# Token groups of 512, 512 and 256 in place of four of 320, in the gMLP stage and the two merges of an encoder trunk

### Which function is being tuned?

```python
h = rmsnorm(x, norm1_g[l])
z = jnp.einsum('bld,de->ble', h, w_in[l])                  # 1024 -> 9 x 1024 columns
u, v, q, i, z_f, z_b, g_o, g_a, g_b = split_cols(z)
ya = gmlp_branch(jax.nn.gelu(u), jax.nn.gelu(v), a_vnorm_g[l], a_spatial_w[l], a_spatial_b[l])
yb = hgrn2_branch(q, i, z_f, z_b, lbs[:, l], b_onorm_g[l], g_o)
m = (jax.nn.sigmoid(g_a) * jnp.einsum('bla,ad->bld', ya, w_branch_a[l])
     + jax.nn.sigmoid(g_b) * jnp.einsum('blc,cd->bld', yb, w_branch_b[l]))
x = x + jnp.einsum('bld,de->ble', m, w_out[l])
...
def gmlp_branch(u, v, vnorm_g, w_s, b_s):
    v = rmsnorm(v, vnorm_g)
    vc = v.reshape(Bn, n, A_CHUNK, A_GROUPS, A_GROUP_DIM)
    s = jnp.einsum('gts,bnsgc->bntgc', w_s, vc) + b_s.T[None, None, :, :, None]
    return u * s.reshape(Bn, L, D_A)
```

### What does the change do?

`WeightStream` gets a list of token slices. gMLP and both merges pass three slices (512, 512 and 256 tokens); the recurrence keeps four of 320. All counts of semaphores follow the number of groups, here 3 for a tile and 6 for a round of two tiles. The transposes of gMLP's v tiles come after the first group in place of the second, and the position mixing after the second in place of the third. In a merge's first round the branch product asks for all row pieces from the group on that ends beyond token 640, and ScalarE's sigmoids of that round stand after other pieces (3, 8 and 14 in place of 2, 6, 10 and 14).

```diff
@@ -42,6 +42,8 @@
 EPS = 1e-6
 PART = 320
 PARTS = T // PART
+EVEN = tuple(slice(i * PART, (i + 1) * PART) for i in range(PARTS))
+WIDE = (slice(0, 512), slice(512, 1024), slice(1024, T))
 LEVELS = 7
 TILE = 32
 INNER = 6
@@ -128,8 +130,10 @@
 
 
 
-    def __init__(self, st, per, first_tile=None):
+    def __init__(self, st, per, first_tile=None, cuts=EVEN):
         self.st, self.per = st, per
+        self.cuts, self.parts = cuts, len(cuts)
+        assert per * self.parts % 2 == 0
         self.prepared = int(first_tile is not None)
         ring = 2 if per % 2 == 0 else 3
         self.raw_slot = [t % 2 for t in range(per)]
@@ -167,7 +171,7 @@
         n = self.per * r + t - self.back(self.slot, t)
         turn = self.raw_slot.count(rs) * r + self.raw_slot[:t + 1].count(rs)
 
-        act.wait_ge(self.group_done, PARTS * (n + 1 + CREDIT))
+        act.wait_ge(self.group_done, self.parts * (n + 1 + CREDIT))
         act.wait_ge(self.loaded[rs], 16 * turn)
         nc.scalar.activation(self.hi[s][:], self.raw[rs][:], ACT.Copy).then_inc(self.hi_ready, 1)
 
@@ -180,13 +184,14 @@
 
     def multiply(self, nc, pe, r, t, part, x_hi, x_lo, rows=None):
 
-        g = PARTS * t + part
+        g = self.parts * t + part
         s, b = self.slot[t], g % 2
         if part == 0:
             pe.wait_ge(self.lo_ready, self.per * r + t + 1 + CREDIT)
 
-        pe.wait_ge(self.bank_free[b], PARTS // 2 * self.per * r + g // 2 + CREDIT)
-        out, c = self.out[b][:, 0:PART], slice(part * PART, (part + 1) * PART)
+        pe.wait_ge(self.bank_free[b], self.parts * self.per // 2 * r + g // 2 + CREDIT)
+        c = self.cuts[part]
+        out = self.out[b][:, 0:c.stop - c.start]
         for k in range(KC):
             if rows is not None:
                 rows.ready(pe, k + 1)
@@ -197,17 +202,17 @@
 
     def result(self, eng, r, t, part):
 
-        g = PARTS * t + part
-        eng.wait_ge(self.group_done, PARTS * self.per * r + g + 1 + PARTS * CREDIT)
-        return self.out[g % 2][:, 0:PART], self.bank_free[g % 2]
+        g, c = self.parts * t + part, self.cuts[part]
+        eng.wait_ge(self.group_done, self.parts * self.per * r + g + 1 + self.parts * CREDIT)
+        return self.out[g % 2][:, 0:c.stop - c.start], self.bank_free[g % 2]
 
     def moved(self, eng, r, t):
 
         for b in range(2):
-            eng.wait_ge(self.bank_free[b], PARTS // 2 * (self.per * r + t + 1) + CREDIT)
+            eng.wait_ge(self.bank_free[b], self.parts * self.per // 2 * r + (self.parts * (t + 1) + 1 - b) // 2 + CREDIT)
 
     def pe_credit(self, pe):
-        pe.sem_inc(self.group_done, PARTS * CREDIT)
+        pe.sem_inc(self.group_done, self.parts * CREDIT)
 
     def act_credit(self, act):
         act.sem_inc(self.hi_ready, CREDIT + self.prepared)
@@ -897,7 +902,7 @@
 
     PER, ROUNDS = 2, GROUPS // 2
     with Stage(nc, "gm") as st:
-        W = WeightStream(st, PER, C.first_tile)
+        W = WeightStream(st, PER, C.first_tile, WIDE)
         v = st.sb("v", [P, GROUPS, T])
         act_out = [st.sb(f"act_out{t}", [P, T]) for t in range(PER)]
         vn = [st.sb(f"vn{t}", [P, T]) for t in range(PER)]
@@ -933,15 +938,15 @@
 
         def pe_v_round(pe, r, first):
             for t in range(PER):
-                for part in range(PARTS):
+                for part in range(W.parts):
                     W.multiply(nc, pe, r, t, part, h_hi, h_lo)
-                    if part == 1 and not (first and t == 0):
+                    if part == 0 and not (first and t == 0):
                         pe_turn_v(pe, *((r, 0) if t == 1 else (r - 1, 1)))
 
         def act_move(act, r, t):
-            for part in range(PARTS):
+            for part, c in enumerate(W.cuts):
                 out, free = W.result(act, r, t, part)
-                nc.scalar.activation(act_out[t][:, part * PART:(part + 1) * PART], out,
+                nc.scalar.activation(act_out[t][:, c], out,
                                      ACT.Gelu_apprx_tanh).then_inc(free, 1)
 
         def act_v_round(act, r):
@@ -995,13 +1000,13 @@
             for t in range(PER):
                 n = PER * i + t
                 out, turned = bank_set(t)
-                for part in range(PARTS):
+                for part in range(W.parts):
                     W.multiply(nc, pe, ROUNDS + i, t, part, h_hi, h_lo)
                     if part == 0:
                         pe.wait_ge(ws_loaded[t], 16 * (i + 1))
                         pe.wait_ge(s["wsT_ready"], n - 1 + CREDIT)
                         nc.tensor.transpose(turned, ws[t][:], C.ident[:]).then_inc(s["ws_turned"], 1)
-                    if part == 2:
+                    if part == 1:
                         pe.wait_ge(s["wsT_ready"], n + 1 + CREDIT)
                         pe.wait_ge(s["vn_ready"], n + 1)
                         pe.wait_ge(s["mix_scaled"], n - 1 + CREDIT)
@@ -1170,25 +1175,25 @@
         def sp_tail(sp, r):
 
             if adds:
-                sp.wait_ge(s["added"], PARTS * (r + 1) + PARTS * CREDIT)
+                sp.wait_ge(s["added"], W.parts * (r + 1 + CREDIT))
             else:
                 W.moved(sp, r, BRANCH)
             sp.dma_start(m_out[bass.ds(r * P, P), :], m[:]).then_inc(s["m_stored"], 16)
 
         def sp_prev(sp, r):
             if adds:
-                sp.wait_ge(s["added"], PARTS * (r + CREDIT))
+                sp.wait_ge(s["added"], W.parts * (r + CREDIT))
                 st.stand(sp)
                 sp.dma_start(m_prev[:], m_in[bass.ds(r * P, P), :]).then_inc(s["m_prev_loaded"], 16)
 
         def act_gate(act, r, part):
             out, free = W.result(act, r, GATE, part)
-            nc.scalar.activation(sg[:, part * PART:(part + 1) * PART], out, ACT.Sigmoid).then_inc(free, 1)
+            nc.scalar.activation(sg[:, W.cuts[part]], out, ACT.Sigmoid).then_inc(free, 1)
 
         def act_round(act, r, last):
             W.split_hi(nc, act, r, BRANCH)
             W.moved(act, r - 1, BRANCH)
-            for part in range(PARTS):
+            for part in range(W.parts):
                 act_gate(act, r, part)
             if not last:
                 W.split_hi(nc, act, r + 1, GATE)
@@ -1198,13 +1203,12 @@
             dve.wait_ge(s["m_stored"], 16 * (r + CREDIT))
             if adds:
                 dve.wait_ge(s["m_prev_loaded"], 16 * (r + 1))
-            for part in range(PARTS):
-                c = slice(part * PART, (part + 1) * PART)
+            for part, c in enumerate(W.cuts):
                 out, free = W.result(dve, r, BRANCH, part)
                 nc.vector.tensor_tensor(m[:, c], out, sg[:, c], ALU.mult).then_inc(free, 1)
                 if adds:
-                    W_done = PARTS // 2 * (PER * r + BRANCH) + part // 2 + 1 + CREDIT
-                    dve.wait_ge(W.bank_free[(PARTS * BRANCH + part) % 2], W_done)
+                    g = W.parts * BRANCH + part
+                    dve.wait_ge(W.bank_free[g % 2], W.parts * PER // 2 * r + g // 2 + 1 + CREDIT)
                     nc.vector.tensor_tensor(m[:, c], m[:, c], m_prev[:, c], ALU.add).then_inc(s["added"], 1)
 
         with st.block() as block:
@@ -1230,7 +1234,7 @@
             def _(act):
                 W.act_credit(act)
 
-                gate_after = {len(rows.pieces) * (part + 1) // PARTS - 2: part for part in range(PARTS)}
+                gate_after = {len(rows.pieces) * (part + 1) // W.parts - 2: part for part in range(W.parts)}
                 for i in range(len(rows.pieces)):
                     rows.split_hi(nc, act, i)
                     if i == 1:
@@ -1259,12 +1263,12 @@
                 W.pe_credit(pe)
 
                 def pe_round(r, first):
-                    for part in range(PARTS):
+                    for part in range(W.parts):
                         W.multiply(nc, pe, r, GATE, part, h_hi, h_lo)
-                    for part in range(PARTS):
+                    for part, c in enumerate(W.cuts):
                         if first:
 
-                            rows.ready(pe, KC * (1 + 2 * part // PARTS))
+                            rows.ready(pe, KC * (1 + (c.stop > T // 2)))
                         W.multiply(nc, pe, r, BRANCH, part, y_hi, y_lo)
 
                 pe_round(0, True)
@@ -1273,7 +1277,7 @@
 
             @block.vector
             def _(dve):
-                dve.sem_inc(s["added"], PARTS * CREDIT)
+                dve.sem_inc(s["added"], W.parts * CREDIT)
                 rows.split_lo(dve, nc.vector, 1, rows.lo_odd)
                 rows.ready(dve)
                 with dve.Fori(0, KC) as r:
```

### Where does the old version spend its time?

How to read it: one execution, slowest core, us unless ns; L and a number is a source line. 1 busy time by engine, 2 the same in 40 slices (tenths; PEclk the granted TensorE clock), 3 DMA queues, 4 the chain that set the end, 5 groups by cost and what they waited for, 6 DMA issues and landing times. The chain is left out here.

```text
span 2602.3 us, 58453 instructions
## 1 busy us (share of the span) xinstructions
PE 2409.1 (93%) x25099; PEld 2231.3 (86%) x25099; DVE 1262.3 (49%) x1669; ACT 1026.4 (39%) x1478; POOL 400.7 (15%) x272
## 2 busy tenths in 40 slices
PE   4999999999999999999957997992999999999995
PEld 4999999999999999999947997882888888888884
DVE  4123320005557457457462111336677676666775
ACT  4222131113333333333323111222667666676674
POOL 2221131111111101111103110002211112112110
PEclk7999999999999999999978998995999999999998
DMA  3012242111101101101005232823787877878875
GB/s 122 26 36 81 82 128 60 52 61 34 36 27 44 35 26 44 35 26 44 27 2 162 73 100 87 284 105 119 268 304 283 314 299 274 303 282 312 304 277 224
DMA packets 186129, 351.53 MB, mean 135 GB/s; under 512 B 10848, under 2 KB 113248, under 8 KB 185984
## 3 DMA queue, kind: packets, MB, share of 16 engines
q1 hardware_dynamic: 179648, 327.78, 35.4%
q0 software_dynamic: 6336, 21.63, 3.1%
HBM read 302.20 MB, written 47.19 MB: 134 GB/s over the span
## 5 line engine op out<-in xcount | busy, mean ns | idle before, releaser
L1832 DVE TENSOR_TENSOR ex_w_lo<-ex_raw,ex_w_hi 128x1024 fp32r<-128x1024 f32 x256 | 306.0, 1222 | 136.2 <-ACT ex_w_hi L1824 133.1
L1824 ACT ACTIVATE ex_w_hi<-ex_raw 128x1024 fp32r<-128x1024 f32 x256 | 266.2, 1059 | 58.8 <-PE ex_out L2090 57.1
L193 PE MATMUL hg_proj<-trunk_h_hi,hg_w_hi 128*128 128x320 f32 x768 | 244.7, 319 | 2.7 <-issue 2.7
L195 PE MATMUL hg_proj<-trunk_h_hi,hg_w_lo 128*128 128x320 f32 x768 | 238.1, 310 | 1.1 <-issue 1.1
L194 PE MATMUL hg_proj<-trunk_h_lo,hg_w_hi 128*128 128x320 f32 x768 | 237.9, 310 | 0.0
L2088 PE MATMUL ex_out<-ex_w_hi,ex_x_hi 128*128 128x512 f32 x512 | 205.4, 401 | 2.2 <-DVE ex_x_lo L1850 2.2
L2089 PE MATMUL ex_out<-ex_w_hi,ex_x_lo 128*128 128x512 f32 x512 | 200.4, 391 | 0.0
L2090 PE MATMUL ex_out<-ex_w_lo,ex_x_hi 128*128 128x512 f32 x512 | 200.1, 391 | 0.0
L193 PE MATMUL hg_proj<-trunk_h_hi,trunk_w_hi 128*128 128x320 f32 x512 | 162.6, 318 | 4.6 <-ACTq L215 4.6
L1824 ACT ACTIVATE ex_w_hi<-all_raw 128x1024 fp32r<-128x1024 f32 x128 | 133.2, 1057 | 79.2 <-PE ex_out L2090 66.8
L195 PE MATMUL hg_proj<-trunk_h_hi,trunk_w_lo 128*128 128x320 f32 x512 | 159.3, 311 | 0.0
(11 more groups left out here) (341 smaller groups left out, 6166.8 us busy)
## 6 DMA issues: line engine op xcount, KB each, us to landing
all_raw<-in_w_exp_gate_dram SPq DMA_DIRECT2D x32, 2048.0 KB, 11.7
ex_raw<-in_w_exp_up_dram SPq DMA_DIRECT2D x32, 2048.0 KB, 10.5
ex_raw<-in_w_exp_down_dram SPq DMA_DIRECT2D x32, 2048.0 KB, 17.5
trunk_w_raw<-in_w_in_dram SPq DMA_DIRECT2D x48, 512.0 KB, 4.2
hg_w_raw<-in_w_in_dram SPq DMA_DIRECT2D x16, 512.0 KB, 4.9
ya<-gm_ya SPq DMA_DIRECT2D x8, 640.0 KB, 3.5
m_a<-ma_m SPq DMA_DIRECT2D x8, 640.0 KB, 3.5
yb<-hg_Kt_b SPq DMA_DIRECT2D x8, 640.0 KB, 5.0
```

The source lines that it names most:

```text
L193: nc.tensor.matmul(out, self.hi[s][:, k, :], x_hi[:, k, c], start=(k == 0), stop=False)
L195: mm = nc.tensor.matmul(out, self.lo[s][:, k, :], x_hi[:, k, c], start=False, stop=(k == KC - 1))
L1824: nc.scalar.activation(w_hi[u % RING][:], src, ACT.Copy).then_inc(s["w_hi_ready"], 1)
L1832: ops.tensor_tensor(w_lo[u % RING][:], src, w_hi[u % RING][:].bitcast(F32), ALU.subtract).then_inc(s["w_lo_ready"], 1)
```

### What were the times without the change?

| | us |
|---|---|
| median of 3 runs | 2606.61 (2605.63 to 2610.04) |
| span of the profiled execution | 2602.3 |
| TensorE matmul busy | 2409.1 (93% of the span) |
| TensorE weight load busy | 2231.3 (86%) |
| VectorE busy | 1262.3 (49%) |
| ScalarE busy | 1026.4 (39%) |
| GpSimd busy | 400.7 (15%) |
| gMLP projections, first to last matmul start | 51.8 to 313.6 |
| merge a projections, first to last matmul start | 319.8 to 553.5 |
| merge b projections, first to last matmul start | 1370.6 to 1609.9 |

### What was expected?

TensorE was taken as the limit in gMLP and both merges. Gains of 15.4 + 6.4 = 21.8 us, with the merges' first rounds cancelling, of which 21 were kept, gave 2585.5 us, range 2577 to 2594.

### What happened to the run time?

Faster: a run takes 0.72% less time than it did.

| | before | after |
|---|---|---|
| median, us | 2607.15 (2605.63 to 2610.04, 4 runs) | 2587.48 (2586.08 to 2589.04, 4 runs) |
| ratio | | 0.9928, 95% interval 0.9917 to 0.994 |
| span of the profiled execution, us | 2602.3 | 2584.8 |
| TensorE matmul busy, us | 2409.1 | 2392.9 |
| TensorE weight load busy, us | 2231.3 | 2121.0 |

The account below looks back on a forecast made before the run.

Parts of the forecast that it names:

- first step: gMLP and both merges: each matmul carries about 13.5 ns that no column pays for; 15.4 us less over 48 tiles.
- second step: Joint of gMLP's two passes: two groups of 512 cover ScalarE's absence (10.9 us instead of 7.0); about 6.4 us go.
- third step: Merges' first round: about 2 us lost in merge a, about 2 us given back in merge b; these cancel.
- The rival: gMLP and merges: 146.7 ns is the weight loads' pace, 256 columns stay there, 2622 or 2616 us; chance of slower 0.05.

### Why was the prediction right in its direction and size, and which terms were off?

The forecast was 2585.5 us (2577 to 2594), from two gains and one joint that comes out even; the kernel took 2587.48 us, 19.7 us less than before where 21 were forecast.

**Main cause: fewer matmuls for the same columns.** The first step was that each matmul carries some 13.5 ns that no column pays for, from the distance between starts at 320 columns (146.7 ns) and at 512 (226.6 ns). It gave 120 ns for 256 columns, which was an estimate; the kernel after steps at 120.0 ns. The three lie on one line: (226.6 - 120.0) / 256 = 0.416 ns a column, and 120.0 - 256 x 0.416 = 13.4 ns besides. In the merges, where TensorE is busy without a gap at full clock both before and after, a steady tile went from 96 matmuls in 14.08 us to 72 in 13.78 us. With five groups of 256 in place of four of 320 (120 matmuls, same columns) it took 14.40 us and the kernel 2625.53 us, 19.5 us more than before. That is the main cause of the outcome: about 12 us over the 42 steady tiles, against 6.6 us at the joint below. What in the engine makes up the 13.4 ns, the weight load before each matmul or the matmul itself, no run here tells apart, since each matmul has its own load. They belong to the full clock: at the lower level the same matmuls step at their columns alone (last section).

The Trainium skill, "TensorE: Matmul & The Clock Gate", section "Back-to-back issue gap", has the step of an isolated matmul, with no weight load counted in, as columns / 2.4 plus 2.5 ns. The trace, where each matmul has its own load, agrees with the slope and not with the constant, which is 13.4 ns here; an estimate by that page would be 24 x 2.5 ns = 0.06 us a tile, a fifth of what was measured.

**The size of this term was a little too high.** 0.32 us a tile and 15.4 us over 48 tiles were forecast. A steady merge tile gave 0.30 us (14.08 to 13.78). A steady gMLP tile, in which other matmuls stand between the groups, gave only about 0.25 us (v tiles 15.17 to 14.93 us, u tiles 16.41 to 16.16 us). 28 x 0.30 + 14 x 0.25 = 11.9 us for the 42 steady tiles, where 42 x 0.32 = 13.4 us were forecast. In gMLP the first matmuls of a 512 group behind the transposes start further apart than 0.227 us, in the timeline of after:

```profile
117.87 1.25 PE L936 MATMUL gm_G<-all_ident,gm_act_out 128*128 128x128 f32 x10
118.88 0.48 PE L198 MATMUL gm_proj<-trunk_h_hi,trunk_w_hi 128*128 128x512 f32 x1
119.19 0.40 PE L199 MATMUL gm_proj<-trunk_h_lo,trunk_w_hi 128*128 128x512 f32 x1
119.42 0.40 PE L200 MATMUL gm_proj<-trunk_h_hi,trunk_w_lo 128*128 128x512 f32 x1
119.66 0.40 PE L198 MATMUL gm_proj<-trunk_h_hi,trunk_w_hi 128*128 128x512 f32 x1
```

The first one takes 0.31 us to the next, 0.08 us above the pace, but a group of 320 paid that too at this place (0.23 us, at 106.22 us in the trace of before). The following ones are what is new: 0.23 to 0.24 us apart for some ten matmuls, where those of 320 were at their pace of 0.147 us at once. What makes them slower stays open.

**The joint of gMLP's two passes.** The second step was that two groups of 512 cover the time in which ScalarE waits for the variance of v and moves no bank, so that TensorE's 3.87 us of idle time and the low clock behind it, 6.4 us together, go. The first u tile fell from 23.08 to 16.26 us; less the 0.25 us of the pace that is 6.6 us. With the wait for the variance taken out of the kernel before, the same tile fell to 16.50 us and the kernel to 2599.91 us; taken out of the kernel after, it stayed at 16.27 us. So the wait was the cause, and the longer groups hide it without shortening it: ScalarE still waits 6.52 us. The position mixing, which the change put behind the second group, covers only the last 0.2 us or so. This is why gMLP alone, with a third of the tiles, brought 11.6 us when the merges kept their groups of 320, against 18.5 us for the whole change by the same runs of the kernel before.

**The merges' first rounds.** The third step was a loss of about 2 us in merge a, since the second branch group asks for all rows, and a gain of about 2 us in merge b, since the third group no longer stands behind an unmoved bank. The pace of these tiles was counted in the first step. The two traces have +2.8 us (36.73 to 39.49) and -3.3 us (42.30 to 39.00); less the 0.6 us that a round's two tiles gain by the pace, that is +3.4 and -2.7 us. These rounds differ from run to run, so over all traces: with groups of 320, merge a took 36.73, 37.96 and 38.51 us and merge b 42.30, 41.67 and 42.37 us; with the wide groups, merge a 39.49 and 39.64 us and merge b 39.00 and 40.18 us. By the means that is +1.8 and -2.5 us, or +2.4 and -1.9 us less the pace, near the forecast.

In merge b that is partly luck, since two sides were left out. With groups of 320 TensorE waited not only 3.08 us for VectorE but also 1.76, 2.42 and 1.35 us for ScalarE's sigmoids to free a bank, and all four waits went. But the wait for all rows came in merge b too, 4.03 us, where the forecast priced it in merge a alone, and the first branch group waits 2.47 us for the low half of its weight tile: 8.6 us of waits went and 6.5 us came. In merge a, too, the first branch group now waits 3.24 us for that low half, in a place that cost 2.06 us before, for row pieces. The gate tile ends earlier now, 15.4 us after the first matmul in place of 17.2 us in merge a, and the low half isn't ready then. In sum over the two traces the first rounds gave 0.5 us; with the 11.9 us of the steady tiles and the 6.6 us of the joint that is 19.0 of the 19.4 us by which gMLP and the two merges became shorter.

**The rival** was that 146.7 ns is the pace of the weight loads, so that 256 columns would stay at it and the kernel take 2616 to 2622 us. The 120.0 ns rule it out: with a load before each, matmuls go faster than that, although a weight load is listed with 188 ns. These records overlap, and a weight load busy for 14.08 of 14.08 us before didn't make it the limit.

### What carries over to other kernels?

Read a pipelined matmul's price from start to start at two lengths, for the same kind of operands and at the same granted clock, split it into a part by column and a part by instruction, and check that the shortest group of the new cut still follows the line. Fewer and longer groups can pay even if they are uneven, as 512, 512 and 256 in place of four of 320 did here. And look at what a longer group does to the joints: two banks of longer groups cover a longer absence of the engine that empties them, but a group that reaches further asks for more of its input at once.

### What did the runs show of the hardware?

The fixed part of a matmul's price stands at the full clock alone. Where the granted clock is 0.50, its lower level, in gMLP's first tile of the kernel before and after, 12 steps of 320 columns take 3.20 us, 266.7 ns each, and 6 steps of 512 columns 2.56 us, 426.7 ns each:

```profile
52.45 0.47 PE L195 MATMUL gm_proj<-trunk_h_hi,trunk_w_lo 128*128 128x320 f32 x1
...
55.65 0.46 PE L195 MATMUL gm_proj<-trunk_h_hi,trunk_w_lo 128*128 128x320 f32 x1
```

```profile
52.77 0.63 PE L200 MATMUL gm_proj<-trunk_h_hi,trunk_w_lo 128*128 128x512 f32 x1
...
55.33 0.63 PE L200 MATMUL gm_proj<-trunk_h_hi,trunk_w_lo 128*128 128x512 f32 x1
```

That is 160 ns for 192 columns, 0.833 ns a column, and 320 x 0.833 = 266.7 ns leaves nothing besides. Nor does the line hold for other operands: matmuls of 512 columns on plain float32, not rounded halves, start 429 ns apart in the recurrence at a granted clock of 1.00 (four from 687.48 us in the trace of before), each with its own weight load.

The length of an idle stretch alone didn't set the clock behind it. In the kernel before, merge a's first branch group began after 2.06 us of idle time, and its window shows a granted clock of 0.75:

```profile
339.11:345.93 6.82, 5.29 (x24) 5.05 (x25) 2.84 (x3) 3.42 (x6) 3.90 (x3) 0.75 0.71 230
```

In the kernel after, merge b's began after 2.47 us, and its window shows 0.98:

```profile
1377.92:1387.64 9.72, 5.69 (x24) 4.43 (x25) 6.60 (x4) 4.59 (x7) 6.24 (x4) 0.98 0.45 158
```

24 matmuls kept TensorE busy for 5.69 us there with 512 columns each, against 5.29 us with 320 columns at a granted clock of 0.75, where the full pace gives 3.52 us (24 x 146.7 ns). What set the clock in either place stays open.
